# A decoder step on one core: six early feed-forward units instead of seven, loaded in wider rows, in a new order

## The chip, the cores and the metric

The kernel runs on one core of a Trainium2 chip. Time is device microseconds of one execution. The kernel before took 487.6 us (median of 3 runs, 484.94 to 490.33).

## What is computed

One layer of a hybrid decoder, for a prompt of 256 rows and for 8 samples with one new row each, whose 2048 past keys and values lie in a paged cache. All data is float32.

```python
z = x @ w_in                                   # (1024 -> 3072): q | k | v | B | C | h
att = attend(q, k, v)                          # 8 heads x 64; samples: block-sparse over 16 pages
conv_y = causal_dwconv(gc * h, conv_buf, w_conv)
mix = concat([att, gb * conv_y]) @ w_out
x1 = layer_norm(alpha * x + mix, ln1_g, ln1_b)
up = causal_dwconv(x1 @ w_up, ffn_buf, w_fconv)  # (1024 -> 2 x 2816), a and g
f = (silu(a) * g) @ w_down
y = layer_norm(alpha * x1 + f, ln2_g, ln2_b)
```

A sample attends to its best 3 of 8 blocks of 256 past positions. The kernel scores all 2048 positions and masks the blocks that lose, so it reads the whole cache of the 8 samples: 128 pages of keys and 128 pages of values, 256 KB each.

## The kernel before

Each engine runs a hand-written list of instructions in order, tied to the others by semaphores; nothing is moved at build time. Engines are PE (matmul), DVE and ACT (vector and activation work), POOL, and SP, which issues most transfers, in order, each after its own waits.

**Keys.** DVE multiplies the keys of four pages by a sample's query (`multiply(j)`, j from 0 to 31) and sums them (`reduce(j)`); ACT sums the fourth page of most groups (`sum_products(j)`). `scan(j)` is multiply j + 1 and reduce j. Four SBUF slots hold the keys; `load_keys(b, s)` waits until the slot has been read. Meanwhile PE computes the projection in 24 tiles (`z_tile`), the prompt's attention (`head_...`), rows of k and v (`kv_rows`), and the own-key scores (line 1413: one matmul that waits for DVE's `own_products`, with four ACT copies behind it at line 663).

**Values.** A value group v (0 to 31, four pages, 1 MB) is loaded by four DMAs of 256 KB in 2 KB rows and used by PE in four column-packed matmuls (`values(b, s)`, line 1467). Seven homes in SBUF hold them; `HOMES` names the home of each, and `load_values(v)` waits (`s_vused`) until the group that was there before has been used. From value 9 on, homes 0 to 5 are in turn, in this order: 0, 4, 1, 5, 2, 3, 0, 4, 1, 5, 2, 0, 1, 2, 3, 4, 5, 0, 1, 2, 3, 4, 5.

**Softmax of the samples.** It runs in two halves of four samples: gate sums on PE, penalties on DVE and PE, maxima, shift, exponentials on ACT, sums and denominators, then the weights `sample_weights(b)` that `values(b, ...)` needs. `sample_outputs(b)` (PE, four transposes), `masked_values(b)` and `sample_columns(b)` (DVE) fold a sample's result.

**Mix and first normalisation.** `mix_tile(m)` and `residual(m)` give the prompt's residual rows; PE turns them, DVE takes statistics (line 1029), POOL the inverse deviation, ACT normalises row tile 0 (line 722) and DVE row tile 1 (line 1044); PE turns them back (line 1546) and ACT scales them into x1 (line 729).

**Feed-forward.** The 22 units are 128 columns of a and 128 of g each (1 MB of w_up). The first E = 7, the early units, run in plain float32 for the prompt rows only, between the values: `early_half(u, a)` is eight matmuls (line 1242), then `early_scaled` and `silu` (ACT), `early_convolved` and `gated` (DVE). Each is loaded by two DMAs in 512 B rows. The other NL = 15, the late units, split weights and activations into a high and a low part, for prompt and samples together: 48 matmuls a unit (`up_tiles`, lines 1632 to 1634), behind `up_high` (ACT) and `low` (DVE). For the samples' rows the early units are done later in groups of two units (line 1616), each group copied by ACT (line 772) and turned. Between early and late stands the samples' own chain: the sample mix on PE (line 1592), copies, row sums (line 1602), statistics, normalisation, turns, the sample groups. Then come the late units, the down projection in eight tiles and the second normalisation.

The order of the loads on SP around the last keys (lines 418 to 434) and of PE between x1 and the sample mix (lines 1548 to 1587) is what the change rewrites most.

## Time and profile before

| what | value |
|---|---|
| runs shown | 490.33, 487.60, 484.94 us (median 487.6) |
| profiled execution | 488.61 us, of which 486.8 us span |
| busy, share of the span | PE 432.3 us (89%), DVE 294.7 (61%), ACT 184.4 (38%), POOL 84.1 (17%) |
| DMA | 124.85 MB, 256 GB/s over the span |

The span is the time from the first to the last instruction of the profiled execution. A row of the trace gives start and length in us, engine, source line, operation, what it writes and reads, and how many instructions the row merges; in square brackets stands how long the engine was idle before it and what ended that wait. Matmuls are pipelined: rows of PE overlap a little at their ends, so start to start is the better measure. The granted clock of TensorE is 1.00 at 2.4 GHz and 0.50 at 1.2 GHz. A DMA share above 1 means that the 16 DMA engines had overlapping packets throughout.

### The profile page before, as it was taken

Reading aid. Unit: us, or ns where it says so; the run is one execution under the profiler, and the core shown is the slowest. Engines: PE = TensorE matmul, PEld = TensorE weight load, DVE = VectorE, ACT = ScalarE, POOL = GpSimd, SP = SyncE. Lnnn points to the kernel's source line nnn. Section 1 sums busy time; section 2 is a strip of 40 time slices with the busy share of each in tenths; the row PEclk is TensorE's granted clock in tenths of the full one; section 3 lists DMA queues with packets and bytes.
Section 4 is the critical chain, followed back from the end, with each engine's and each line's share of the span. In section 5 each row is a group of like instructions: output and inputs, shape, how many; then the busy total and the mean of one; then the engine's idle time right before and its main releaser. Section 6 shows DMA issues by size and latency. Waiting matters only on the chain. (4 is left out here: it accounts for less than half of the span.)

```text
span 486.8 us, 8294 instructions
## 1 busy us (share of the span) xinstructions
PE 432.3 (89%) x2951; PEld 352.1 (72%) x2951; DVE 294.7 (61%) x367; ACT 184.4 (38%) x713; POOL 84.1 (17%) x115
## 2 busy tenths in 40 slices
PE   5999969989899993799968797999999996999990
PEld 5678847866767761467524375999999996999990
DVE  0567769999989878526122245257777767243527
ACT  1566446764455433412001122245555553333300
POOL 1003000795120000000000240352122115000002
PEclk9999989999999998799979999899999998999996
DMA  8999998996959999999999963066666684576302
GB/s 306 339 326 386 396 387 312 340 337 196 398 188 374 386 395 355 335 339 340 356 363 357 367 186 88 1 174 174 174 174 179 183 223 119 153 205 170 87 1 89
DMA packets 115791, 124.85 MB, mean 256 GB/s; under 512 B 5866, under 2 KB 74291, under 8 KB 115704
## 3 DMA queue, kind: packets, MB, share of 16 engines
q1 hardware_dynamic: 108454, 107.55, 69.0%
q10 hardware_dynamic: 7296, 16.78, 9.6%
q8 instruction: 23, 0.38, 0.3%
q14 instruction: 18, 0.15, 0.1%
HBM read 121.90 MB, written 2.61 MB: 256 GB/s over the span
## 5 line engine op out<-in xcount | busy, mean ns | idle before, releaser
L1086 DVE TENSOR_TENSOR wlo<-KV,whi 128x2048 fp32r<-128x2048 f32 (+1 forms) x23 | 59.5, 2588 | 68.4 <-ACT whi L751 36.9
L1296 PE MATMUL ps<-xT,wring 128*128 128x264 f32 x384 | 92.5, 396 | 0.0
L837 DVE TENSOR_TENSOR qk<-KV,qk 128x2048 f32<-128x2048 f32 x32 | 74.0, 2315 | 26.9 <-DMA KV<-in_cache_k 17.1
L1296 PEld LDWEIGHTS ps<-xT,wring 128*128 128x128 f32 x384 | 73.2, 194 | 15.9 <-issue 4.0
L582 ACT ACTIVATE qk<-qk 128x64 f32<-128x64 f32 x224 | 53.8, 242 | 42.3 <-DVE qk L837 42.3
L1632 PE MATMUL ps<-x1h,whi 128*128 128x264 f32 x240 | 68.9, 287 | 0.4
L1634 PE MATMUL ps<-x1h,wlo 128*128 128x264 f32 x240 | 68.0, 283 | 0.0
L1633 PE MATMUL ps<-x1l,whi 128*128 128x264 f32 x240 | 68.0, 283 | 0.0
L845 DVE TENSOR_REDUCE T<-qk 128x24 f32<-128x1536 f32 (+1 forms) x32 | 58.0, 1812 | 0.0
L1632 PE MATMUL ps<-fh,whi 128*128 128x264 f32 x176 | 50.9, 289 | 4.7 <-POOL fl L545 4.7
L1633 PE MATMUL ps<-fl,whi 128*128 128x264 f32 x176 | 50.6, 288 | 0.0
L1634 PE MATMUL ps<-fh,wlo 128*128 128x264 f32 x176 | 50.5, 287 | 0.0
L1632 PEld LDWEIGHTS ps<-x1h,whi 128*128 128x128 f32 x240 | 45.2, 188 | 1.8 <-issue 1.7
L1633 PEld LDWEIGHTS ps<-x1l,whi 128*128 128x128 f32 x240 | 45.2, 188 | 0.0
L1634 PEld LDWEIGHTS ps<-x1h,wlo 128*128 128x128 f32 x240 | 45.0, 188 | 0.0
L751 ACT ACTIVATE whi<-KV 128x2048 fp32r<-128x2048 f32 x15 | 28.7, 1915 | 39.5 <-PE ps L1634 39.5
L1066 DVE SCALAR_TENSOR_TENSOR U<-ps,stT,U 128x255 f32<-128x255 f32 (+1 forms) x88 | 36.2, 473 | 9.7 <-ACT uptail L741 9.7
L582 ACT ACTIVATION_READ_ACCUMULATOR qk<-qk 128x1 f32 x224 | 41.9, 187 | 0.0
L1632 PEld LDWEIGHTS ps<-fh,whi 128*128 128x128 f32 x176 | 33.9, 193 | 4.9 <-issue 4.9
L1633 PEld LDWEIGHTS ps<-fl,whi 128*128 128x128 f32 x176 | 33.9, 193 | 0.0
L1634 PEld LDWEIGHTS ps<-fh,wlo 128*128 128x128 f32 x176 | 33.7, 192 | 0.0
L756 ACT ACTIVATE whi<-KV 128x2816 fp32r<-128x2816 f32 x8 | 20.4, 2554 | 29.2 <-PE ps L1634 29.2
(198 smaller groups left out, 596.6 us busy)
## 6 DMA issues: line engine op xcount, KB each, us to landing
KV<-in_cache_k SPq DMA_DIRECT2D x128, 256.0 KB, 6.6
KV<-in_cache_v SPq DMA_DIRECT2D x60, 256.0 KB, 4.8
KV<-in_w_ffn_up SPq DMA_DIRECT2D x30, 512.0 KB, 5.2
wring<-in_cache_v SPq DMA_DIRECT2D x56, 256.0 KB, 5.3
wring<-in_w_in ACTq DMA_DIRECT2D x6, 2048.0 KB, 14.4
KV<-in_w_ffn_down SPq DMA_DIRECT2D x8, 1408.0 KB, 7.0
zbuf<-in_cache_v SPq DMA_DIRECT2D x12, 256.0 KB, 6.2
zbuf<-in_w_ffn_up SPq DMA_DIRECT2D x6, 512.0 KB, 8.8
```

The lines of the kernel that those rows point to most:

```text
L582: ins = nc.scalar.activation(x, x, ACT.Copy, accum_out=T[:, b // 4, GP * s + GD, b % 4 * NH + h:b % 4 * NH + h + 1])
L751: nc.scalar.activation(whi[s][:, 0:UNIT], w2[s][:, 0:UNIT], ACT.Copy).then_inc(s_hi, 1)
L756: nc.scalar.activation(whi[s], w2[s], ACT.Copy).then_inc(s_hi, 1)
L837: nc.vector.tensor_tensor(prod[:, j % 2, :].rearrange("p (g d) -> p g d", g=GP), kv[:, s], q, ALU.mult).then_inc(s_kused, 1)
L845: nc.vector.tensor_reduce(dst, prod[:, j % 2, 0:n * DA].rearrange("p (g h d) -> p g h d", h=NH, d=DH), AX.X, ALU.add).then_inc(s_red, 1)
L1066: nc.vector.scalar_tensor_tensor(out, bank[:, 0:n], tap(u + a * FT, k), out, ALU.mult, ALU.add)\
L1086: nc.vector.tensor_tensor(wlo[s][:, 0:n], w2[s][:, 0:n], whi[s][:, 0:n], ALU.subtract).then_inc(s_lo, 1)
L1296: ins = nc.tensor.matmul(ps[:, z_bank(n), 0:R], w[:, k, i * P:(i + 1) * P], xT[:, k, :], start=k == 0, stop=k == KT - 1)
L1632: nc.tensor.matmul(out, wh[k], xh[k], start=k == 0, stop=False)
L1633: nc.tensor.matmul(out, wh[k], xl[k], start=False, stop=False)
L1634: ins = nc.tensor.matmul(out, wl[k], xh[k], start=False, stop=k == n - 1)
```

## The change

The first four early units are loaded as one block of 4 MB in four DMAs of 1 MB with 2 KB rows (`load_quad`), units 4 and 5 as a pair in two DMAs of 1 MB with 1 KB rows (`load_pair`). The first quarter of the block is issued after the key load (5, 0), the second in the place of value 8, the third and fourth behind the last keys and ahead of value 8; the pairs follow values 24 and 27. E becomes 6 and NL 16: what was early unit 6 becomes a late unit. On DVE `residual(7)` and the statistics stand ahead of `multiply(31)`, and both last key sums behind the normalised rows. The second softmax is put between early units on DVE, ACT and PE. The own-key matmul and its copies move from behind `z_tile(9)` to behind `kv_rows(2)`. The sample groups become three. PSUM banks of the down projection and semaphore counts follow the new parity.

```diff
@@ early units: homes in SBUF
-E = 7
+E = 6
+QUAD = 4
+ES = E // 2
...
-        early_home = [zbuf[:, UNIT:2 * UNIT], zbuf[:, 2 * UNIT:3 * UNIT], zbuf[:, 0:UNIT], qk[:, 0, 0:UNIT],
-                      qk[:, 0, UNIT:2 * UNIT], wring[:, 0, 0:UNIT], wring[:, 0, UNIT:2 * UNIT]]
-        early = [h.rearrange("p (k a n) -> p k a n", k=KT, a=2) for h in early_home]
+        quad_home = [qk[:, 0, 0:UNIT], zbuf[:, UNIT:2 * UNIT], zbuf[:, 2 * UNIT:3 * UNIT], zbuf[:, 0:UNIT]]
+        quads = [h.rearrange("p (k n) -> p k n", k=KT // 2) for h in quad_home]
+        pairs = [wring[:, 0, a * UNIT:(a + 1) * UNIT].rearrange("p (k n) -> p k n", k=KT) for a in range(2)]
+        def early(u, k, a):
+            if u < QUAD:
+                return quads[2 * a + k // 4][:, k % 4, u * P:(u + 1) * P]
+            return pairs[a][:, k, (u - QUAD) * P:(u - QUAD + 1) * P]
@@ SP: loads
-            def load_early(u):
-                if u < 2:
+            def load_quad(i):
+                a, k = i // 2, i % 2 * 4
+                if i == 0:
+                    sp.wait_ge(s_kused, 4 * SLOTS)
+                elif i < 3:
...
-                elif u == 2:
+                else:
                     sp.wait_ge(s_vused, 7)
-                elif u < 5:
-                    sp.wait_ge(s_kused, NS * SLOTS)
-                else:
-                    sp.wait_ge(s_mix, KT)
-                for a in range(2):
-                    sp.dma_start(early[u][:, :, a, :], wup[:, :, u * P + a * FF:u * P + a * FF + P]).then_inc(s_eu[u], 16)
+                sp.dma_start(quads[i], wup[:, k:k + 4, a * FF:a * FF + QUAD * P]).then_inc(s_eu[i], 16)
+            def load_pair(a):
+                sp.wait_ge(s_mix, KT)
+                first = a * FF + QUAD * P
+                sp.dma_start(pairs[a], wup[:, :, first:first + 2 * P]).then_inc(s_eu[4 + a], 16)
...
             load_keys(5, 0, ids)
+            load_quad(0)
...
-            load_values(8, ids_v)
+            load_quad(1)
             load_keys(7, 3, ids)
-            load_early(0)
+            load_quad(2)
+            load_quad(3)
+            load_values(8, ids_v)
             load_values(9, ids_v)
             load_values(10, ids_v)
             load_values(11, ids_v)
-            load_early(1)
...
-                    if v in (12, 14, 17, 20, 24):
-                        load_early(2 + (12, 14, 17, 20, 24).index(v))
+                    if v in (24, 27):
+                        load_pair((24, 27).index(v))
@@ ACT: own scores after kv_rows(2) instead of after z_tile(9); second softmax
-            exponentials(1)
-            nc.scalar.activation(idle, nhalf[:, 0:1], ACT.Silu)
...
-            for u in range(5):
+            early_scaled(0)
+            early_scaled(1)
+            exponentials(1)
+            nc.scalar.activation(idle, nhalf[:, 0:1], ACT.Silu)
+            silu(0)
+            silu(1)
+            for u in range(2, E - 2):
                 early_scaled(u)
                 silu(u)
@@ DVE: residuals, statistics, key sums; second softmax
             residual(6)
+            residual(7)
             scan(29)
-            residual(7)
-            multiply(31)
             dve.wait_ge(s_n1, KT)
...
-            reduce(30)
+            multiply(31)
             dve.wait_ge(s_rstd, 1)
...
+            reduce(30)
             reduce(31)
             masked_values(1)
             sample_weights(3)
...
+            gate_penalties(1)
+            token_max(1)
+            early_convolved(0)
+            max_diagonal(1)
             masked_values(2)
+            shifted_scores(1)
+            early_convolved(1)
+            probability_sums(1)
+            denominators(1)
+            own_weights(1)
             sample_weights(4)
-            early_convolved(0)
             gated(0)
+            gated(1)
             sample_columns(1)
@@ PE: early units and values
-            gate_sums(1)
-            values(2, 1)
-            penalties(1)
-            values(2, 2)
-            values(2, 3)
             pe.wait_ge(s_x1, KT)
...
             early_half(0, 0)
+            value_range(9, 11)
+            gate_sums(1)
+            early_half(0, 1)
+            penalties(1)
+            value_range(11, 12)
+            early_half(1, 0)
             max_rows(1)
...
+            value_range(16, 19)
+            early_half(2, 1)
+            value_range(19, 20)
+            sample_outputs(2)
+            value_range(20, 22)
+            early_half(3, 0)
+            sample_outputs(3)
+            value_range(22, 25)
+            early_half(3, 1)
+            value_range(25, 28)
+            sample_outputs(4)
+            value_range(28, 32)
+            sample_outputs(5)
+            sample_outputs(6)
+            early_half(4, 0)
+            sample_outputs(7)
+            early_half(4, 1)
...
-            for i in range(4):
-                units = range(2 * i, min(2 * i + 2, E))
+            for i in range(ES):
+                units = range(2 * i, 2 * i + 2)
```

SP, around the load of the last keys. KV is the key slots (and value homes 0 to 3), wring with in_cache_v is value homes 4 and 5, zbuf with in_w_ffn_up is an early unit; ISA rows only compute an address. Before: value 8, the last keys, early unit 0, value 9.

```order
L325 TENSOR_LOAD pt
L332 ISA
L332 DMA wring<-in_cache_v 128x512
...
L332 DMA KV<-in_cache_k 128x512
L385 DMA zbuf<-in_w_ffn_up 128x8x128 x2
L332 ISA
L332 DMA KV<-in_cache_v 128x512
```

With the change: the second quarter, the last keys, two quarters, value 8.

```order
L333 TENSOR_LOAD pt
L391 DMA zbuf<-in_w_ffn_up 128x4x512
L340 ISA
L340 DMA KV<-in_cache_k 128x512
...
L391 DMA zbuf<-in_w_ffn_up 128x4x512 x2
L340 ISA
L340 DMA wring<-in_cache_v 128x512
```

What moved: value 8 (wring) stood ahead of the last keys and now stands behind them and two more megabytes of w_up.

PE, from value 8 (the first row) through the turns of the normalised rows (ident, rows) to the first early units (catT). Before:

```order
L1467 MATMUL ps<-wring,Pw 32x512 x4
L1246 MATMUL ps<-ident,rows 128x128 x16
L1358 MATMUL ps<-ones,T 32x1 x16
L1467 MATMUL ps<-KV,Pw 32x512 x4
L1369 MATMUL ps<-alibi,ident 128x512
L1371 MATMUL ps<-penx,ones 128x512
L1467 MATMUL ps<-wring,Pw 32x512 x4
L1467 MATMUL ps<-KV,Pw 32x512 x4
L1242 MATMUL ps<-catT,zbuf 128x256 x8
L1246 MATMUL ps<-ident,smax 32x128
L1467 MATMUL ps<-wring,Pw 32x512 x4
```

With the change:

```order
L1481 MATMUL ps<-wring,Pw 32x512 x4
L1260 MATMUL ps<-ident,rows 128x128 x16
L1256 MATMUL ps<-catT,qk 128x256 x4
L1256 MATMUL ps<-catT,zbuf 128x256 x4
L1481 MATMUL ps<-KV,Pw 32x512 x4
L1481 MATMUL ps<-wring,Pw 32x512 x4
L1372 MATMUL ps<-ones,T 32x1 x16
L1256 MATMUL ps<-catT,zbuf 128x256 x8
L1383 MATMUL ps<-alibi,ident 128x512
L1385 MATMUL ps<-penx,ones 128x512
L1481 MATMUL ps<-KV,Pw 32x512 x4
```

What moved: the first early half stands directly behind the turns, and gate sums, penalties and values 9 to 11 stand between early halves; value 8 is still ahead of the turns.

PE, the end of the values (KV and wring with Pw), sample outputs (ident, OM) and the last early halves ahead of the sample mix (wo_att, xsP). Before:

```order
L1467 MATMUL ps<-KV,Pw 32x512 x12
L1246 MATMUL ps<-ident,OM 128x128 x4
L1242 MATMUL ps<-catT,qk 128x256 x8
L1467 MATMUL ps<-KV,Pw 32x512 x4
L1467 MATMUL ps<-wring,Pw 32x512 x8
L1246 MATMUL ps<-ident,OM 128x128 x4
L1242 MATMUL ps<-catT,wring 128x256 x8
L1246 MATMUL ps<-ident,OM 128x128 x4
L1242 MATMUL ps<-catT,wring 128x256 x8
L1592 MATMUL ps<-wo_att,xsP 32x512 x8
```

With the change:

```order
L1256 MATMUL ps<-catT,zbuf 128x256 x8
L1481 MATMUL ps<-wring,Pw 32x512 x4
L1481 MATMUL ps<-KV,Pw 32x512 x8
L1260 MATMUL ps<-ident,OM 128x128 x4
L1481 MATMUL ps<-KV,Pw 32x512 x8
L1481 MATMUL ps<-wring,Pw 32x512 x8
L1260 MATMUL ps<-ident,OM 128x128 x8
L1256 MATMUL ps<-catT,wring 128x256 x8
L1260 MATMUL ps<-ident,OM 128x128 x4
L1256 MATMUL ps<-catT,wring 128x256 x8
L1617 MATMUL ps<-wo_att,xsP 32x512 x8
```

What moved: no early half stands between values 25 and 31 any more, and two sample outputs stand behind value 31 ahead of the last two halves.

## Rows read from the trace of the kernel before

**Rows 1.** Page: busy us, share, instructions; costliest group of ACT.

```profile
PE 432.3 (89%) x2951; PEld 352.1 (72%) x2951; DVE 294.7 (61%) x367; ACT 184.4 (38%) x713; POOL 84.1 (17%) x115
...
L582 ACT ACTIVATE qk<-qk 128x64 f32<-128x64 f32 x224 | 53.8, 242 | 42.3 <-DVE qk L837 42.3
```

**Rows 2.** Windows: stretch, its length, busy us by engine, clock, DMA share, GB/s.

```profile
core 0: us, PE busy (x) PEld busy (x) DVE busy (x) ACT busy (x) POOL busy (x), PEclk, DMA share, GB/s
110.00:120.00 10.00, 9.70 (x39) 6.67 (x39) 9.79 (x20) 5.17 (x28) 4.95 (x9) 1.00 0.58 197
189.00:278.50 89.50, 73.28 (x428) 43.60 (x427) 34.45 (x70) 15.61 (x48) 2.40 (x5) 0.91 1.07 352
312.00:401.30 89.30, 88.92 (x720) 87.60 (x720) 60.43 (x82) 44.87 (x84) 24.74 (x37) 1.00 0.64 174
234.00:238.00 4.00, 4.00 (x24) 2.89 (x23) 0.00 (x0) 0.46 (x2) 0.00 (x0) 1.00 1.05 386
277.00:280.50 3.50, 2.37 (x19) 1.12 (x16) 2.00 (x5) 0.42 (x1) 3.26 (x7) 1.00 1.20 301
69.70:75.00 5.30, 5.29 (x13) 4.26 (x14) 3.23 (x2) 1.58 (x13) 0.00 (x0) 0.50 1.05 386
249.00:256.00 7.00, 5.58 (x17) 3.20 (x18) 0.00 (x0) 0.00 (x0) 0.00 (x0) 0.51 1.08 358
256.00:278.50 22.50, 17.89 (x114) 9.47 (x113) 6.60 (x14) 2.64 (x8) 1.68 (x4) 1.00 1.06 368
```

**Rows 3.** Timeline of PE, 204 to 290 us.

```profile
204.09 1.13 PE L1369 MATMUL ps<-alibi,ident 128*128 128x512 f32 x2 [0.94 <-DVE penx L894]
...
238.31 1.06 PE L1467 MATMUL ps<-KV,Pw 128*32 128x512 f32 x8
239.30 3.72 PE L1242 MATMUL ps<-catT,qk 128*128 128x256 f32 x16
...
250.41 1.94 PE L1467 MATMUL ps<-KV,Pw 128*32 128x512 f32 x8 [2.13 <-DMA KV<-in_cache_v]
252.28 5.52 PE L1242 MATMUL ps<-catT,qk 128*128 128x256 f32 x16
...
278.49 1.07 PE L1467 MATMUL ps<-wring,Pw 128*32 128x512 f32 x8 [1.13 <-DMA wring<-in_cache_v]
279.49 0.66 PE L1246 MATMUL ps<-ident,OM 128*128 128x128 f32 x4
...
287.42 1.92 PE L1592 MATMUL ps<-wo_att,xsP 128*32 128x512 f32 x16
```

**Rows 4.** Timeline: last keys on DVE, value 8 and turns on PE, x1 on ACT.

```profile
189.04 2.29 DVE L837 TENSOR_TENSOR qk<-KV,qk 128x2048 f32<-128x2048 f32 x1 [1.21 <-DMA KV<-in_cache_k]
...
190.00 1.59 PE L1467 MATMUL ps<-wring,Pw 128*32 128x512 f32 x8
197.35 3.65 PE L1246 MATMUL ps<-ident,rows 128*128 128x128 f32 x16 [5.76 <-ACT rows L722]
...
198.05 3.75 ACT L729 ACTIVATE catT<-ps,lnT 128x256 f32<-128x256 f32 x8 [0.84 <-PE ps L1246]
```

**Rows 5.** Line 332 from 141.3 to 143.3 us: issue to landing of value 1.

```profile
DMA to landing us min/median/max: 2.8/3.3/4.1
```

**Rows 6.** Timeline of ACT: copies of the last two sample groups.

```profile
309.59 0.28 ACT L772 ACTIVATE ev<-ps 128x128 f32<-128x128 f32 x1 [1.47 <-PE ps L1616]
311.31 0.28 ACT L772 ACTIVATE ev<-ps 128x128 f32<-128x128 f32 x1 [1.44 <-PE ps L1616]
```

**Rows 7.** Timeline: tile 9, own-key matmul, first key row copy, first gate sums.

```profile
61.46 3.83 PE L1296 MATMUL ps<-xT,wring 128*128 128x264 f32 x16
69.71 0.69 PE L1413 MATMUL ps<-ownT,ones 128*128 128x64 f32 x2 [4.43 <-DVE ownT L880]
...
79.69 0.57 ACT L594 ACTIVATE rows<-ps 128x512 f32<-128x512 f32 x1
...
108.87 1.15 PE L1358 MATMUL ps<-ones,T 128*32 128x1 f32 x32 [1.25 <-issue]
```

More of the change, by code:

```diff
@@ L672, in _ @@
             kv_rows(2)
+            act.wait_ge(s_ownps, 1)
+            own = T[:, :, NPAGE, :].rearrange("p x (b t s) -> p t x b s", t=4, s=2)
+            for t in range(4):
+                nc.scalar.activation(own[:, t], ps[:, 4, 16 * t:16 * t + 16].rearrange("p (x b s) -> p x b s", x=2, s=2),
+                                     ACT.Copy).then_inc(s_ownT, 1)
             sum_products(12)
@@ L1418, in _ @@
             kv_rows(2)
+            pe.wait_ge(s_own, 1)
+            nc.tensor.matmul(ps[:, 4, 0:64], ones, ownT.rearrange("p m s -> p (m s)"), start=True, stop=True)\
+                .then_inc(s_ownps, 1)
             head_scores(1)
@@ L1609, in _ @@
             pe.wait_ge(s_xsp, 1)
-            for i in range(4):
-                units = range(2 * i, min(2 * i + 2, E))
+            for i in range(ES):
+                units = range(2 * i, 2 * i + 2)
                 for k in range(KT):
```

107 lines of the change are left out of this document (40 added, 67 removed).

## Prediction, made before the changed kernel ran

> **What bounds the kernel now.** I read the page first: PE is busy for 89% of the span [rows 1], so no engine is short of work on average and the answer lies in which stage PE waits, and for what. I then cut the span into stages [rows 2]. From 312.0 to 401.3 us PE is busy 88.92 of 89.30 us at the full clock: the fifteen late units are PE's own work, 89.3 / 15 = 5.95 us each, and anything added there is paid in full. From 189.0 to 278.5 us the DMA share is above 1 and PE is busy 73 of 89.5 us: this stage is set by transfers. Value 31 is the last to land there, PE waits for it until 278.49, and behind it stand 8.9 us of PE work up to the sample mix at 287.42 [rows 3]. From the sample mix to the first late unit runs a chain of short steps that the change leaves as it is but for its last group.
>
> The transfer stage has a price per megabyte. Where only 2 KB rows move, the queues make 386 GB/s, so 1 MB (1.049 million bytes) takes 2.72 us; where almost only 512 B rows move they make 301 GB/s, 3.5 us [rows 2]. The whole stage gives the price in mixed traffic: from key 31's landing at 189.04 [rows 4] to value 31 at 278.49 went 23 values and seven early units, 89.5 us; less 23 x 2.72 = 62.6 this leaves 26.9 us for seven, 3.85 us for an early megabyte. The Trainium skill (DMA: Bandwidth & Descriptors, Specifications) gives 512 B as the smallest transfer that runs at line rate; by that a 512 B row would cost what a 2 KB row costs, and the pairs below would be 1.2 us cheaper in the sum. The trace does not bear it out: 301 against 386 GB/s.
>
> **What the change takes from the transfers.** Seven megabytes at 3.85 = 27 us become four at 2.72, one of them issued near 109 us, where the DMA share is 0.58 [rows 2] and nothing waits, and two pairs in 1 KB rows. No row shows 1 KB rows; they lie between 2.72 and 3.85, I take 3.3. In the stage that is 2 x 2.72 + 2 x 3.3 = 12.0 us (the second block goes where value 8 went, ahead of key 31, megabyte for megabyte), so 15 us less, of which value 8 takes back 2.7 by moving into the stage. Whether that reaches the end depends on PE and on when value homes come free, in three steps.
>
> **Step 1, the start of the early units.** Residual 7, the statistics and multiply 31 change places on DVE. Before, multiply 31 ran at 189.04, the statistics behind it, and the turns of the normalised rows began at 197.35 [rows 4]. Now the statistics run ahead of multiply 31; ACT must still sum key 31's products, eight steps of 0.24 us [rows 1], ahead of its normalise, and they wait for multiply 31, so rows are ready about 1.2 us sooner, near 196.2. But PE's queue holds value 8 ahead of those turns, and value 8 is now issued after two blocks: 189.04 + 3 x 2.72 = 197.2. Its four matmuls take 1.0 us at the full clock and 1.6 at the lower one, as at 190.00 [rows 4]. The turns begin at 198.2 to 198.8 instead of 197.35; I take 1.0 us later. The bounds are 1.2 us sooner (value 8 in time) and 2 us later. The turns end at 202.0, x1 is complete 0.8 later, at 202.8.
>
> **Step 2, PE up to value 19.** Before, 201.0 (end of the turns) to 239.37 (end of value 19) held six early halves, values 9 to 19, the second softmax's matmuls and two sample outputs [rows 3]: 38.4 us, nearly all busy (the longest wait is 0.94 us). The change does the same work in another order, with one sample output (0.6 us) later. Interleaving the softmax hides DVE's steps, but PE had other work there before too, so it saves only that 0.94 us, which a new wait of value 16 for its weights (behind the second denominators) gives back. So value 19 ends at 202.8 + 38.4 - 0.6 = 240.6, 1.2 us later than before.
>
> **Step 3, the transfers behind value 19.** SP issues in order and each value waits until the one before it in its home has been read. Homes go 13, 19, 22, 28 for one slot, so value 22 and all behind it cannot be issued before value 19 has been read, here at 240.6. Before, the queue stayed full meanwhile, with early units issued between values; now those lie in front and the queue has run dry. A first quarter into an idle queue lands 2.8 us after its issue [rows 5], of which 0.7 is its own time, so data flows from 240.6 + 2.1 = 242.7. Behind stand ten values and two pairs: 10 x 2.72 + 2 x 3.3 = 33.8 us. Value 31 lands at 276.5, 2.0 us sooner than the 278.49 of before. Of the 15 us saved 2 arrive; the rest is an idle queue between 197 and 243.
>
> Behind value 31 PE now has the value (1.0), three sample outputs (1.9) and two halves (2 x 3.65, a row's 3.72 less its overlap with the next), 10.2 us [rows 3]: 286.7 at the full clock. But from about 257 to 276 PE gets one value (1.0 us of work) each 2.7 us. The granted clock fell to 0.51 in 249 to 256 [rows 2] after two such waits; then a half took 5.52 instead of 3.72 and a value 1.94 instead of 1.06 [rows 3]. I add 2.4 us (bounds 0 and 3.6): the sample mix starts at 289.1, 1.7 us later than before.
>
> **The rest.** One late unit more: +5.95. The early samples' groups fall from four to three; the copies of the last two stood 1.72 us apart [rows 6]: -1.7. The own-key matmul moves from behind tile 9 to behind the copied key rows. It ended a PE wait of 4.4 us (65.3 to 69.7), after which tile 10 ran at clock 0.50 [rows 2, 7]. But PE's next kv_rows step waits for ACT's copy at 79.69 [rows 7] in either order. Tiles 10 and 11, 3.7 us each, now end at 73.7 and PE waits from there to 80.3: the wait only moves, and the fall of the clock with it, onto tile 12, which nothing covers. That costs 0.5 us for the moved matmul and up to 2.5 us of slow clock; the gate sums' wait of 1.25 us at 108.87 [rows 7] takes that much back. Value 1's load and the keys behind it on SP wait for the last tile. I take +1.0, bounds 0 and 3. The larger semaphore counts, other PSUM banks and register changes cost nothing.
>
> **Sum.** +1.0 (tiles) + 1.7 (sample mix) - 1.7 (groups) + 5.95 (late unit) = +6.95 us. Against the profiled execution's 488.6 us (span 486.8 and 1.8 around it) that is 495.5; the median of the runs shown is 1.0 lower, so 494.5.
>
> **Rivals.** (a) *The same, without the clock and the tile loss*: the waits in 257 to 276 are mostly 1.7 us each, and from 256 to 278.5 before, where PE was busy 17.9 of 22.5 us with waits between, the granted clock stayed at 1.00 [rows 2]. Then -2.4 and -1.0: 491.1, within 1%. (b) *The relief arrives, faster*: if values 22 to 31 were there in time, PE would go from 240.6 through 12 values, four halves and six sample outputs, 12 + 14.6 + 3.6 = 30.2 us, and start the sample mix at 270.8, 16.6 sooner; with -1.7 and +5.95 that is 475. It needs the queue to be refilled sooner: for a gain of 1% value 31 must land by 268, so value 19 must have been read by 232, 8.5 us sooner than in step 2. For it: 15 us fewer transfers. Against it: the chain of homes, and step 2 is all PE work. (c) *More waits*: value 8 and the softmax late together with a slow first half, 2 to 4 us on top: 497 to 499.
>
> **Chances.** Forecast 0.55 (its own range 491.5 to 498), (a) 0.25, (b) 0.10, (c) 0.10. The runs before spread from 484.9 to 490.3, so a change within 1% (482.7 to 492.5) can hardly be told from none. The forecast but its lowest part and (c) are slower, (a) the same. The range 487.5 to 499 takes in the forecast, (a) and the bounds of pairs, clock and tiles; it leaves out (b) and the worst of (c).
>
> **What would show it.** Value 8 waited for until 197; a PE wait of 6 us before the own-key matmul; the DMA share well under 1 between 220 and 243; each of values 25 to 31 waited for; clock near 0.5 at 265 to 280; sample mix at 287 to 291; three sample groups, 1.7 us apart; sixteen late units of 5.95. A sample mix before 283 would prove the forecast wrong, through step 2 or 3.

## The result, and the profile after

The changed kernel took 494.5 us (median of 4 runs, 492.09 to 497.26), the kernel before 487.1 beside it (median of 4, 484.94 to 490.33): ratio 1.0161, 95% interval 1.0114 to 1.0208. It is slower by more than 1%, as forecast; the forecast time was 494.5. The profiled execution took 494.46 us with a span of 492.7, which is 5.9 more than the span of the execution whose rows stand above.

Page of the changed kernel, busy time of each engine:

```profile
PE 435.2 (88%) x2934; PEld 353.2 (72%) x2934; DVE 296.6 (60%) x368; ACT 185.4 (38%) x714; POOL 83.0 (17%) x115
```

Its windows (columns as in [rows 2]): three pieces of the stretch of the values, that stretch as a whole, and the late units:

```profile
215.00:245.00 30.00, 29.06 (x176) 18.50 (x174) 13.43 (x33) 4.98 (x12) 0.00 (x0) 1.00 0.71 231
220.00:235.00 15.00, 14.06 (x88) 8.84 (x85) 6.67 (x17) 3.66 (x8) 0.00 (x0) 1.00 0.67 216
262.00:280.00 18.00, 11.99 (x51) 3.09 (x52) 1.38 (x3) 0.00 (x0) 6.07 (x12) 0.51 1.10 357
189.00:278.50 89.50, 69.28 (x393) 37.27 (x393) 28.39 (x58) 14.07 (x44) 7.00 (x10) 0.82 0.94 325
311.40:406.60 95.20, 95.03 (x769) 93.66 (x768) 64.41 (x88) 48.03 (x90) 22.81 (x37) 1.00 0.65 175
```

From 189 to 278.5 us the DMA share was 1.07 [rows 2] and is 0.94 now, and nearly all that was saved shows as a gap: 0.71 between 215 and 245 us, and 0.67 between 220 and 235, with PE busy 14.06 of 15 us at the full clock. Between 262 and 280 us the transfers are back at 1.10, PE has work for less than 12 of 18 us, and the granted clock is 0.51. The late units took 95.20 us for sixteen, 5.95 each.

Timeline of PE, changed kernel (compare [rows 3, 4]):

```profile
195.28 1.94 PE L1481 MATMUL ps<-wring,Pw 128*32 128x512 f32 x8 [13.22 <-DMA wring<-in_cache_v]
197.14 3.68 PE L1260 MATMUL ps<-ident,rows 128*128 128x128 f32 x16
201.67 2.00 PE L1256 MATMUL ps<-catT,qk 128*128 128x256 f32 x8 [0.85 <-ACT catT L742]
...
237.79 1.06 PE L1481 MATMUL ps<-KV,Pw 128*32 128x512 f32 x8
...
247.45 1.06 PE L1481 MATMUL ps<-KV,Pw 128*32 128x512 f32 x8 [1.08 <-DMA KV<-in_cache_v]
251.39 1.41 PE L1481 MATMUL ps<-wring,Pw 128*32 128x512 f32 x8 [2.87 <-DMA wring<-in_cache_v]
252.73 5.02 PE L1256 MATMUL ps<-catT,zbuf 128*128 128x256 f32 x16
...
276.80 1.94 PE L1481 MATMUL ps<-wring,Pw 128*32 128x512 f32 x8 [0.79 <-DMA wring<-in_cache_v]
278.66 1.97 PE L1260 MATMUL ps<-ident,OM 128*128 128x128 f32 x8
280.42 4.75 PE L1256 MATMUL ps<-catT,wring 128*128 128x256 f32 x16
...
289.00 1.92 PE L1617 MATMUL ps<-wo_att,xsP 128*32 128x512 f32 x16
```

The rows are value 8 (a wait of 13.22 us ends with its landing), the turns right behind it, the first part of the first early half, value 19, values 23 and 24, the half behind value 24, value 31, two sample outputs, a half, and the sample mix. Value 31, each of the two outputs and the half behind them take 1.94, about 1.0 and 4.75 us where [rows 3] have 1.07, 0.66 and 3.72.

Timeline of SP, the issue of values 19 to 23 (one row, since nothing else stands between them) and of value 24; then value 22 by itself, from a window that begins behind the issue of value 21:

```profile
221.78 21.58 SPq L340 DMA_DIRECT2D KV<-in_cache_v  x20
244.53 1.96 SPq L340 DMA_DIRECT2D wring<-in_cache_v  x4
```

```profile
239.05 1.88 SPq L340 DMA_DIRECT2D KV<-in_cache_v  x4
```

Value 22 is issued 0.2 us behind the end of value 19 on PE (237.79 + 1.06 = 238.85).

Timeline of ACT, the last two of the three sample groups (compare [rows 6]):

```profile
309.01 0.28 ACT L788 ACTIVATE ev<-ps 128x128 f32<-128x128 f32 x1 [1.41 <-PE ps L1641]
310.76 0.28 ACT L788 ACTIVATE ev<-ps 128x128 f32<-128x128 f32 x1 [1.47 <-PE ps L1641]
```

They stand 1.75 us apart, and the first late unit begins at 311.40, 0.6 us sooner than before.

The start of all this differs from one trace to the next. Value 7's first matmul on PE, which stands at the end of the early part, was at 181.61 us before and at 179.85 after, and lay anywhere from 177.16 to 181.69 in fourteen traces. So the places below are counted from it:

| from value 7 (us) | value 8 | turns | value 19 | value 31 | sample mix |
|---|---|---|---|---|---|
| before | 8.39 | 15.74 | 56.70 | 96.88 | 105.81 |
| after | 15.43 | 17.29 | 57.94 | 96.95 | 109.15 |

Split in this way, the 5.85 us between the two profiled executions (494.46 and 488.61) are: early part -1.76; value 7 to sample mix +3.34; sample mix to the first late unit -2.13 (24.53 to 22.40); late units to the first down product +6.04 (94.19 to 100.23); the rest +0.36.

### The profile page after: what moved, and what is told of

Same layout as the page of the kernel before. It is cut to its first block and busy times, and to the rows that moved or that the text cites. A ratio compares the mean times of both kernels' runs of the same rounds, so it can differ in the third digit from the quotient of the medians.

```text
span 492.7 us, 8259 instructions
## 1 busy us (share of the span) xinstructions
PE 435.2 (88%) x2934; PEld 353.2 (72%) x2934; DVE 296.6 (60%) x368; ACT 185.4 (38%) x714; POOL 83.0 (17%) x115
## 5 line engine op out<-in xcount | busy, mean ns | idle before, releaser
L1095 DVE TENSOR_TENSOR wlo<-KV,whi 128x2048 fp32r<-128x2048 f32 (+1 forms) x24 | 61.8, 2576 | 68.2 <-ACT whi L761 36.2
L1657 PE MATMUL ps<-x1h,whi 128*128 128x264 f32 x256 | 73.8, 288 | 0.2
L1658 PE MATMUL ps<-x1l,whi 128*128 128x264 f32 x256 | 72.7, 284 | 0.0
L1659 PE MATMUL ps<-x1h,wlo 128*128 128x264 f32 x256 | 72.6, 284 | 0.0
L1657 PEld LDWEIGHTS ps<-x1h,whi 128*128 128x128 f32 x256 | 48.2, 188 | 1.7 <-issue 1.4
L1658 PEld LDWEIGHTS ps<-x1l,whi 128*128 128x128 f32 x256 | 48.3, 189 | 0.0
L1659 PEld LDWEIGHTS ps<-x1h,wlo 128*128 128x128 f32 x256 | 48.1, 188 | 0.0
L761 ACT ACTIVATE whi<-KV 128x2048 fp32r<-128x2048 f32 x16 | 30.7, 1916 | 42.3 <-PE ps L1659 42.3
L750 ACT ACTIVATE U<-ps,stT 128x256 f32<-128x256 f32 x12 | 5.0, 470 | 83.8 <-PE ps L1256 83.8
L1481 PE MATMUL ps<-wring,Pw 128*32 128x512 f32 x112 | 17.8, 712 | 18.6 <-DMA wring<-in_cache_v 17.7
```

The source lines that it names most:

```text
L750: nc.scalar.activation(U[:, u % 2, a, :], bank[:, a, :], ACT.Copy, scale=tap(u + a * FT, 2))
L761: nc.scalar.activation(whi[s][:, 0:UNIT], w2[s][:, 0:UNIT], ACT.Copy).then_inc(s_hi, 1)
L1095: nc.vector.tensor_tensor(wlo[s][:, 0:n], w2[s][:, 0:n], whi[s][:, 0:n], ALU.subtract).then_inc(s_lo, 1)
L1481: ins = nc.tensor.matmul(ps[32 * g:32 * g + 32, 6 + b % 2, :], Pw[:, b % 2, GP * s + g, :], home[:, g, :], start=s == 0, stop=s == SLOTS - 1)
L1657: nc.tensor.matmul(out, wh[k], xh[k], start=k == 0, stop=False)
L1658: nc.tensor.matmul(out, wh[k], xl[k], start=False, stop=False)
```

## Experiments

Each ran on a chip beside the kernel before; ratios are to that, with a 95% interval. "The changed kernel" is the one of 494.5 us. The table has the places in each trace, again from value 7; a dash is a value that PE did not wait for.

| run | value 8 | turns | value 19 | value 31 | sample mix |
|---|---|---|---|---|---|
| own-key matmul back | 15.55 | 17.42 | 58.06 | 97.42 | 109.42 |
| value 8 first | 10.23 | 14.09 | 54.70 | 93.36 | 104.19 |
| pairs behind value 21 | 15.08 | 16.95 | 57.60 | 93.63 | 103.00 |
| halves among the last values | 15.30 | 17.17 | 57.81 | - | 102.80 |
| DVE's old order | 15.31 | 17.18 | 59.51 | 98.72 | 110.64 |
| unit 2 behind values 19, 21 | 15.51 | 17.38 | 54.23 | 93.48 | 105.08 |
| pairs behind values 15, 17 | 15.42 | 17.29 | 57.93 | 91.11 | 101.82 |
| three edits | 10.04 | 14.25 | 54.87 | - | 93.82 |
| three edits, own-key matmul back | 10.37 | 14.59 | 56.91 | - | 96.99 |
| three edits, half (2, 1) behind 19 | 10.65 | 14.87 | 53.86 | - | 94.05 |
| 512 B rows | 18.14 | 20.00 | 60.65 | 101.28 | 112.46 |
| extra matmuls | 15.53 | 17.40 | 58.04 | - | 110.87 |

### The own-key matmul put back

```diff
             z_tile(9)
+            pe.wait_ge(s_own, 1)
+            nc.tensor.matmul(ps[:, 4, 0:64], ones, ownT..., start=True, stop=True).then_inc(s_ownps, 1)
             z_tile(10)
...
             kv_rows(2)
-            (the same lines; ACT's four copies move likewise)
```

> The changed kernel with the own-key matmul and its four copies put back behind tile 9, all else as changed. Theory of the prediction (moving it costs about 1.0 us, bounds 0 and 3): with it back, tile 12 runs at the full clock again, value 1 is issued earlier and the kernel is 1 us (0 to 3) faster than the changed one. Rival, from the changed kernel's trace, in which value 1 was issued at 139.60 us and not at 141.36 and the gate sums began without their wait of 1.25 us: the move gained 1.8 us, and with it back the kernel is 1.8 us slower, value 1 issued near 141.4. Second rival: the two executions differ there by chance, and value 1 is issued anywhere from 139 to 142 whatever stands behind tile 9; the time does not move by more than 0.5 us.

496.66 us (6 runs, 496.35 to 497.86), ratio 1.0205 (1.0174 to 1.0237): 2.2 above the changed kernel, with intervals that overlap. The same question on the kernel with three edits, below:

> The three edits together (value 8 ahead of the late blocks, pairs behind values 15 and 17, unit 4's halves among the last values) with the own-key matmul and its copies put back behind tile 9. It asks once more for the price of moving that matmul, on a kernel whose runs spread less. Theory of the prediction: moving it cost 1.0 us (0 to 3), so this kernel is 1 us faster than the three edits alone (480 instead of 481). Rival, from the run of the changed kernel with the matmul put back (496.7 us against 494.5): moving it gained, and this one is 2 us slower (483). Second rival: nothing but chance, within 1 us of 481; the landing of the keys near 70 us, which moved value 7's first matmul between 177.2 and 181.6 us in ten traces, is larger than either.

481.89 us (11 runs, 476.68 to 486.88), ratio 0.9884 (0.9846 to 0.9922), against 480.98 without the edit: no difference clear of noise. Its profiled execution came to the sample mix 3.2 us later than that of the three edits, of which 1.7 us are the first half behind the turns at half clock (5.35 us instead of 3.65). The traces say why the matmul's place does not count. DVE (VectorE) multiplies a group of keys near 70 us, as soon as they have landed. Timeline of DVE, first the changed kernel, then the run with halves among the last values:

```profile
63.36 2.29 DVE L853 TENSOR_TENSOR qk<-KV,qk 128x2048 f32<-128x2048 f32 x1 [0.83 <-DMA KV<-in_cache_k]
69.69 2.29 DVE L853 TENSOR_TENSOR qk<-KV,qk 128x2048 f32<-128x2048 f32 x1 [2.02 <-DMA KV<-in_cache_k]
```

```profile
65.38 2.29 DVE L853 TENSOR_TENSOR qk<-KV,qk 128x2048 f32<-128x2048 f32 x1 [2.56 <-DMA KV<-in_cache_k]
71.80 2.29 DVE L853 TENSOR_TENSOR qk<-KV,qk 128x2048 f32<-128x2048 f32 x1 [2.11 <-DMA KV<-in_cache_k]
```

In the fourteen traces this multiply began between 67.31 and 71.84 us, and value 7's first matmul came 109.5 to 110.4 us behind it in each: 109.84 before, 110.16 after, 109.84 with the matmul put back. So the early part follows DVE's work on the keys, from when those keys land, and the matmul's place costs nothing that shows. PE's wait does move as the prediction has it, ahead of the copied rows, and tile 12 behind it takes 5.53 us where the next tile takes 3.73. Timeline of PE, the changed kernel:

```profile
78.33 1.08 PE L1260 MATMUL ps<-ident,zbuf 128*128 128x128 f32 x4 [3.58 <-ACT rows L607]
...
81.26 5.53 PE L1310 MATMUL ps<-xT,wring 128*128 128x264 f32 x16
```

Where the keys came late the wait is longer, in the run whose keys came at 71.80:

```profile
80.44 1.08 PE L1260 MATMUL ps<-ident,zbuf 128*128 128x128 f32 x4 [6.56 <-ACT rows L607]
```

Before, the same lateness was a wait of 4.43 us at the own-key matmul [rows 7].

### Value 8 ahead of the second and third late blocks

```diff
+            load_values(8, ids_v)
             load_quad(2)
             load_quad(3)
-            load_values(8, ids_v)
```

> The changed kernel with value 8 loaded ahead of the second and third of the late blocks instead of behind them. Theory (step 1 of the prediction): value 8 gates the turns of the normalised rows. In the changed kernel the rows were ready near 193.9 us, but PE stood before value 8 until 195.28 and began the turns at 197.14. With value 8 in front it lands before 192, the turns begin near 194.0, x1 is complete 3 us sooner, value 19 is read 3 us sooner and, since value 22 waits for that, value 31 lands near 274 and the kernel is 3 us faster (491.5 on the scale of 494.5). Rival: the blocks now land later by one value, the first half's second part waits for them, and the transfers behind value 19 are not moved: within 0.7 us of the changed kernel.

492.07 us (4 runs: 487.97, 488.82, 495.32 and 495.61), ratio 1.013 (1.0067 to 1.0193): 2.4 less in the median, too widely spread to tell alone. Its trace is clear. Timeline of PE:

```profile
187.39 1.93 PE L1481 MATMUL ps<-wring,Pw 128*32 128x512 f32 x8 [8.03 <-DMA wring<-in_cache_v]
191.25 3.65 PE L1260 MATMUL ps<-ident,rows 128*128 128x128 f32 x16 [1.92 <-ACT rows L735]
```

Value 8 lands 5.2 us sooner and the turns now wait for ACT's rows: they begin 14.09 instead of 17.29 us behind value 7. Value 19 comes 3.2 us sooner, value 31 3.6, the sample mix 5.0. So value 8 did gate the turns, and that delay went on through value 19's home to value 31, as the theory had it; the last 1.4 us are clock (the halves behind value 31 take 3.62 us each here, against 4.75 and 3.62).

### The pairs in the idle stretch of the queue

```diff
-                    if v in (24, 27):
-                        load_pair((24, 27).index(v))
+                    if v == 21:
+                        load_pair(0)
+                        load_pair(1)
```

> The changed kernel with both pairs loaded ahead of value 22, where the load queue stands still until value 19 has been read, instead of behind values 24 and 27. Theory (step 3 of the prediction): the queue is idle from about 230 to 244 us because value 22 and all behind it wait for value 19's home; two pairs of 3.3 us fit there for nothing. Value 31 then lands 6.6 us sooner, near 270, and the kernel is 5 to 6.6 us faster than the changed one (488 to 489.5). Rival: the transfer of the pairs was not on the path (values 25 to 31 wait for homes that PE frees late), so value 31 lands within 1.5 us of 276.8 and the time moves by less than 1.5 us.

491.43 us (4 runs, 488.62 to 493.92), ratio 1.0109 (1.0061 to 1.0158). From value 19 to value 31 it took 36.03 us instead of 39.01: 3.0 sooner, not 6.6. Timeline of SP:

```profile
234.22 1.05 SPq L396 DMA_DIRECT2D wring<-in_w_ffn_up  x2
237.80 4.60 SPq L340 DMA_DIRECT2D KV<-in_cache_v  x8
```

The pairs were issued only at 234.22, since value 21 ahead of them waits for value 17. A second place:

```diff
-                    if v in (24, 27):
-                        load_pair((24, 27).index(v))
+                    if v in (15, 17):
+                        load_pair((15, 17).index(v))
```

> The changed kernel with the first pair loaded behind value 15 and the second behind value 17. With both pairs behind value 21 the landing of value 31, measured from value 7's first matmul, came only 3.3 us sooner (93.6 instead of 96.95 us) and not 6.6. Theory: value 21 itself waits for value 17's home (read at 232.9 us), so the pairs there could not start until 234 and filled only half of the idle stretch; behind values 15 and 17 they go into the gaps of the queue between 208 and 222 us, value 31 lands near 90.3 from value 7's first matmul, 6.6 us sooner than in the changed kernel, and the sample mix comes 8 to 9 us sooner (100 to 101 instead of 109.2), the clock staying up as it did then. Rival: the transfers behind value 22 take longer as a set than 2.72 us each whatever is taken out, and the landing stays at 93 to 94.

489.46 us (10 runs, 485.14 to 490.12), ratio 1.0036 (1.0000 to 1.0072). From value 19 to value 31: 33.18 us, 5.8 less than in the changed kernel, so a pair cost 2.9 us of the path. The sample mix comes 7.3 us sooner, 1.5 of it by the clock. The relief was there; it had been put where the queue was full.

The earlier run gives the clock's price, too. In it PE came to value 31 at the full clock and did the same work behind it:

```profile
272.57 1.06 PE L1482 MATMUL ps<-wring,Pw 128*32 128x512 f32 x8 [1.75 <-DMA wring<-in_cache_v]
273.57 1.09 PE L1261 MATMUL ps<-ident,OM 128*128 128x128 f32 x8
274.50 3.62 PE L1257 MATMUL ps<-catT,wring 128*128 128x256 f32 x16
...
281.94 1.92 PE L1618 MATMUL ps<-wo_att,xsP 128*32 128x512 f32 x16
```

From value 31 to the sample mix it is 9.37 us here and 12.20 in the changed kernel: 2.83 us of half clock.

### Unit 4's halves among the last values

```diff
             sample_outputs(4)
-            value_range(28, 32)
+            early_half(4, 0)
+            value_range(28, 30)
+            early_half(4, 1)
+            value_range(30, 32)
             sample_outputs(5)
             sample_outputs(6)
-            early_half(4, 0)
             sample_outputs(7)
-            early_half(4, 1)
```

> The changed kernel with the two halves of unit 4 among the last values, where PE waits (ahead of value 28 and ahead of value 30), instead of behind value 31. Theory: transfers set the landing of value 31 (276.8 us in the changed kernel), PE has 5 us of waits between values 28 and 31, and the 8.4 us of the two halves behind it (4.75 and 3.62) are paid in full only because of where they stand; the clock also stays up. The sample mix then starts near 281.5 instead of 289.0, and the kernel is 6 to 8 us faster than the changed one (487 to 488.5). Rival: behind the last sample outputs a chain of ACT and DVE steps, which a half covered, becomes bare, and a late pair holds up the values behind it: gain under 3 us.

489.91 us (10 runs, 486.42 to 491.26), ratio 1.0056 (1.0026 to 1.0085): 4.6 less than the changed kernel. The sample mix comes 6.35 us sooner in the trace; a bare chain does appear behind the last outputs, as the rival said, but it is short. Timeline of PE:

```profile
278.23 1.94 PE L1481 MATMUL ps<-wring,Pw 128*32 128x512 f32 x16
280.11 1.09 PE L1260 MATMUL ps<-ident,OM 128*128 128x128 f32 x8
282.33 0.63 PE L1260 MATMUL ps<-ident,OM 128*128 128x128 f32 x4 [1.14 <-DVE xsP L983]
284.13 1.92 PE L1618 MATMUL ps<-wo_att,xsP 128*32 128x512 f32 x16 [1.17 <-DVE xsP L1130]
```

Two waits of 1.14 and 1.17 us stand where 8.4 us of halves stood.

### VectorE's old order around key 31

```diff
             residual(6)
-            residual(7)
             scan(29)
+            residual(7)
+            multiply(31)
             (statistics)
-            multiply(31)
+            reduce(30)
            (shift, normalised rows)
-            reduce(30)
             reduce(31)
```

> The changed kernel with VectorE's old order around key 31 (its multiply ahead of the statistics, key 30's sum between the statistics and the shift), all else as changed. Theory (step 1 of the prediction): the rows become ready about 1.2 us later or a little more, but PE stands before value 8 until after that anyway, so the turns do not move: from value 7's first matmul to the sample mix 109.2 us, as in the changed kernel, within 0.5. Rival: the rows and not value 8 set the turns; then that distance grows by 1.2 to 3 us. The run also shows how far the early part, which is left as in the changed kernel, moves from one execution to the next: value 7's first matmul was at 177.6 to 181.6 us in the five traces so far.

494.96 us (5 runs, 493.51 to 498.8), ratio 1.016 (1.0107 to 1.0212): as the changed kernel. The turns stay at 17.18 us behind value 7, so DVE's new order gained nothing where it stands. The profiled execution lost 1.6 us on the way to value 19, all in the first half:

```profile
202.09 3.40 PE L1256 MATMUL ps<-catT,qk 128*128 128x256 f32 x8 [1.38 <-ACT catT L742]
205.28 2.22 PE L1256 MATMUL ps<-catT,zbuf 128*128 128x256 f32 x8
```

In the changed kernel the two parts of this half took 2.00 and 1.89 us. The clock was half there; why in this execution and not in the other, no run tells.

### Unit 2 behind values 19 and 21

```diff
-            early_half(2, 0)
             denominators(1)
             sample_outputs(1)
-            value_range(16, 19)
-            early_half(2, 1)
-            value_range(19, 20)
+            value_range(16, 20)
             sample_outputs(2)
+            early_half(2, 0)
             value_range(20, 22)
+            early_half(2, 1)
```

> The changed kernel with unit 2's two halves on PE behind value 19 and behind value 21 instead of ahead of values 16 and 19; no transfer is moved in program order. Theory (steps 2 and 3 of the prediction): value 22 and all behind it wait until PE has read value 19; with 7.4 us of halves no longer ahead of it value 19 is read near 231.5 us instead of 238.9, value 22 is issued 7 us sooner, value 31 lands 6 to 7 us sooner, the halves fill waits, and from value 7's first matmul to the sample mix it takes 101 to 103 us instead of 109.2. The kernel is 6 to 8 us faster than the changed one. Rival: values 20 to 22 are not yet there when PE comes to them (their transfers, not the home, set their landing), so the waits only move ahead and the gain is under 2 us.

492.44 us (10 runs, 485.5 to 494.57), ratio 1.0108 (1.0065 to 1.0151). Value 19 came 3.7 us sooner, not 7.4: without the half in front, PE waited for VectorE's sums, and the clock fell behind that wait. Timeline of PE:

```profile
229.39 0.41 PE L1397 MATMUL ps<-msum,ones 128*128 128x32 f32 x2 [1.67 <-DVE msum L935]
...
232.50 1.95 PE L1481 MATMUL ps<-KV,Pw 128*32 128x512 f32 x8
```

Value 31 came 3.5 us sooner and the sample mix 4.1. So the half did hide the softmax, and the theory's size was wrong; its law held. From value 19 to value 31 it took 39.25 us, against 39.01 in the changed kernel, 39.36 with the own-key matmul back, 38.66 with value 8 first and 39.21 with DVE's old order: whatever moves value 19 moves value 31 by the same amount, as long as the transfers between them stay.

### 512 B rows at the same places

```diff
-                sp.dma_start(quads[i], wup[:, k:k + 4, a * FF:a * FF + QUAD * P]).then_inc(s_eu[i], 16)
+                for u in range(QUAD):
+                    c = a * FF + u * P
+                    sp.dma_start(quads[i][:, :, u * P:(u + 1) * P], wup[:, k:k + 4, c:c + P]).then_inc(s_eu[i], 16)
```

(and the pairs in two transfers each in the same way)

> The changed kernel with every block of four loaded in four transfers of 512 B rows and every pair in two, at the same places in the queue; the bytes and their homes are the same. Theory (the price per megabyte of the prediction: 2.72 us in 2 KB rows, 3.85 in 512 B rows): two blocks stand between key 31 and value 8, so value 8 lands 2.3 us later (17.7 us behind value 7's first matmul instead of 15.4), the turns and value 19 go with it, value 31 lands 39 us behind the reading of value 19 as before plus 0.8 us for each pair, and the kernel is 2.5 to 4 us slower than the changed one (497 to 498.5). Rival (a row of 512 B already moves at the full rate): value 8 lands within 0.5 us of the changed kernel's and the time is the same.

497.55 us (4 runs, 495.53 to 499.31), ratio 1.0234 (1.0190 to 1.0279): 3.1 above the changed kernel. Value 8 lands 2.7 us later (forecast 2.3), and from value 19 to value 31 it takes 40.63 us, 1.6 more (forecast twice 0.8). Timeline of PE, this run:

```profile
196.83 1.93 PE L1485 MATMUL ps<-wring,Pw 128*32 128x512 f32 x8 [15.94 <-DMA wring<-in_cache_v]
```

The theory counted the two blocks between key 31 and value 8. The second quarter stands in the same full queue ahead of key 31, and it moves in this stretch too. Packets of this run from 177.5 us to the landing of value 8, then the window of that stretch and the same one in the changed kernel:

```profile
DMA packets 8031, 6.24 MB, mean 324 GB/s; under 512 B 378, under 2 KB 6522, under 8 KB 8030
```

```profile
177.50:196.80 19.30, 3.39 (x24) 1.98 (x23) 15.25 (x18) 5.13 (x33) 2.80 (x1) 0.69 1.11 324
```

```profile
178.70:195.30 16.60, 3.38 (x28) 2.01 (x27) 13.41 (x15) 5.13 (x33) 2.80 (x1) 0.75 1.05 387
```

The 6522 - 378 = 6144 packets of 512 B are three megabytes. So a megabyte in 512 B rows takes about 0.9 us (2.7 / 3) more than in 2 KB rows, in the middle of the other traffic, and 0.8 more (1.6 / 2) than in the 1 KB rows of the pairs; the theory's 1.13 was too high and its count too low. It is the rate of the transfers and not their larger number on SP: the DMA share is above 1 in both windows, at 324 and 387 GB/s. The Trainium skill (DMA: Bandwidth & Descriptors, Specifications) gives 512 B as the smallest transfer at line rate; the trace does not agree.

### Extra matmuls in the last waits

```diff
+            def busy(n):
+                for i in range(n):
+                    nc.tensor.matmul(ps[:, 2, 0:NPR], ident, x1T[:, 0, 0:NPR], start=True, stop=True)
...
+            value_range(22, 24)
+            busy(8)
+            value_range(24, 25)
             early_half(3, 1)
+            value_range(25, 26)
+            busy(5)
             (likewise 5 behind values 26, 28, 29 and 30, and 12 behind sample_outputs(4))
```

> The changed kernel with extra matmuls on PE (a 128x128 identity against 256 columns of x1, into the bank of unit 2, which is free by then; their result is not used) in the waits for values 24 to 31: eight ahead of value 24, five or twelve ahead of each of values 26 to 31. Nothing else is changed, no transfer is moved. It measures the clock term of the prediction (2.4 us, bounds 0 and 3.6) by itself. Theory: the granted clock falls to half between 262 and 283 us because PE has 1.0 us of work in each 2.7; with the waits filled it stays at 1.00, value 31 still lands 39.0 us behind the reading of value 19, the work from value 31 to the sample mix takes 9.4 us (as where the pairs came early) instead of 12.2, and the half behind value 24 takes 3.7 instead of 5.0; the kernel is 2.8 us faster than the changed one (491.7). Rival (the clock does not depend on these waits, or the fillers hold up the values as much as they gain): value 31 to the sample mix stays at 12, time within 1 us of 494.5 or above.

497.23 us (6 runs, 495.74 to 500.92), ratio 1.0201 (1.0157 to 1.0245): slower, since the fillers were too many. One of these matmuls took 0.47 us (3.72 for eight), so five of them outlasted the wait and PE reached value 31 4.5 us late (it did not wait for it). The price of the clock shows all the same. Windows and timeline of PE:

```profile
262.00:270.00 8.00, 8.00 (x43) 6.11 (x43) 1.29 (x2) 0.00 (x0) 0.00 (x0) 1.00 1.07 377
```

```profile
253.39 3.72 PE L1256 MATMUL ps<-catT,zbuf 128*128 128x256 f32 x16
...
280.90 1.07 PE L1481 MATMUL ps<-wring,Pw 128*32 128x512 f32 x8
...
290.27 1.92 PE L1633 MATMUL ps<-wo_att,xsP 128*32 128x512 f32 x16
```

With PE busy the clock stays at 1.00, the half behind value 24 takes 3.72 instead of 5.02 us, and from value 31 to the sample mix it is 9.37 us again: the same transfers, and 2.83 us less behind them. The Trainium skill (TensorE: Matmul & The Clock Gate, Loop structure matters more than you think) says that a long wait for a transfer between matmuls makes PE go cold and that matmuls should stay back to back; the traces of these two kernels agree, 0.51 with the waits and 1.00 without them.

The waits alone do not settle it, though. With the pairs behind value 21 the last values came as far apart, with waits of 1.15 to 1.75 us in front of values 28 to 31, and the clock stayed at 1.00. Timeline and window of that run:

```profile
264.42 1.07 PE L1482 MATMUL ps<-KV,Pw 128*32 128x512 f32 x8 [1.15 <-DMA KV<-in_cache_v]
267.05 1.06 PE L1482 MATMUL ps<-KV,Pw 128*32 128x512 f32 x8 [1.56 <-DMA KV<-in_cache_v]
269.75 1.06 PE L1482 MATMUL ps<-wring,Pw 128*32 128x512 f32 x8 [1.64 <-DMA wring<-in_cache_v]
```

```profile
263.30:273.50 10.20, 4.12 (x32) 0.66 (x32) 1.29 (x2) 0.00 (x0) 4.82 (x10) 1.00 1.09 358
```

In the changed kernel and six other runs without halves among the last values the clock did fall there. So the price of the half clock is shown, and that work in the waits keeps the clock up; why such waits lower it in one execution and not in another is not.

### Three edits together

Value 8 first, pairs behind values 15 and 17, unit 4's halves among the last values.

> The changed kernel with three edits together: value 8 ahead of the second and third late blocks, the pairs behind values 15 and 17, unit 4's halves among the last values. Theory: the edits take away three different causes (the start of the early units, the idle queue, bare PE work behind value 31), so their gains nearly add until transfers and PE are both full: 23 values and two blocks at 2.72 us and two pairs at 3.3 make 75 us behind key 31, PE has about 76 us from the turns to the sample mix; the distance from value 7's first matmul to the sample mix falls from 109.2 to 91 to 95, and the kernel runs in 477 to 482 us, faster than the kernel before. Rival: the three edits shorten the same wait (each alone gave 5.4 to 6.4 us), so together they give little more than one: 99 to 103 us, 487 to 490.

480.98 us (6 runs, 478.03 to 484.17), ratio 0.9899 (0.9853 to 0.9946): 13.5 us below the changed kernel and faster than the kernel before. The sample mix comes 15.3 us sooner; alone the three edits gave 5.0, 7.3 and 6.4, added up 18.6, so they do nearly add. PE no longer waits for values 28 to 31. Then half (2, 1) was moved as well:

```diff
-            value_range(16, 19)
-            early_half(2, 1)
-            value_range(19, 20)
+            value_range(16, 20)
             sample_outputs(2)
+            early_half(2, 1)
```

> The three edits together, and the second half of unit 2 on PE behind value 19 and the third sample output instead of ahead of value 19. Theory: value 22 waits for value 19's home; with 3.7 us of PE work no longer ahead of it value 19 is read 3.7 us sooner, values 23 and 24, which PE waited for 1.5 and 2.5 us with the three edits, are there in time, and the half behind value 24 keeps the full clock (3.7 instead of 4.8 us): 4 to 5 us faster than the three edits alone (476 to 477). Rival: with these waits gone another takes their place at once (values 25 to 31 land 2.9 us apart whatever PE does), gain under 1.5 us.

478.80 us (6 runs, 476.25 to 480.59), ratio 0.9820 (0.9785 to 0.9856): the fastest of all, 2.2 below the three edits, between theory and rival, with intervals that just touch. Its profiled execution ran the first half behind the turns at half clock (5.80 us instead of 3.65), so value 19 came only 1.0 us sooner and the place of the sample mix (94.05) is no better than 93.82.

## Why the prediction was right

The direction, the time and the mechanism held: the relief on the queue does not arrive, because value 22 waits for value 19's home, and the late unit is paid in full. The steps, one by one:

- **Step 1, value 8 gates the turns.** Forecast: value 8 lands at 197.2, which is 15.6 us behind value 7 (181.61 in that trace); measured 15.43. Turns forecast 1.0 us later than before, measured 1.55 (17.29 against 15.74), inside the bounds. Putting value 8 first showed the cause. DVE's new order was worth nothing because of it: with value 8 first, the turns began 3.2 us sooner, as soon as ACT's rows were there.
- **Step 2, PE up to value 19.** Forecast end at 240.6, 59.0 behind value 7; measured 238.85 - 179.85 = 59.0. That it fits so well is luck: the halves began 21.8 us behind value 7 (201.67 - 179.85) where 21.2 was forecast, and the work from there to the end of value 19 took 37.2 us where 37.8 was forecast. The new wait of value 16 is there (0.94 us), as forecast.
- **Step 3, the landing of value 31.** The law held in five traces (38.7 to 39.4 us from value 19 to value 31, and 5.8 less without the pairs). The size was short: from the end of value 19 forecast 35.9 us, measured 276.80 - 238.85 = 37.95. The 2 us lie at the start: values 22 to 24 took 251.39 - 238.85 = 12.5 us, where first landing and three times 2.72 gave 10.3; behind them 25.4 us, as forecast (seven at 2.72 and two at 3.3, 25.6). SP's timeline has 1.17 us between the end of value 23's issues (221.78 + 21.58 = 243.36) and the first of value 24's, with no backlog to cover it; whether that is the cause, no run isolates. The price of a pair was near: 3.3 taken, 2.9 measured, and 512 B rows cost 0.9 us a megabyte more than 2 KB rows, where the forecast's prices (3.85 and 2.72) had 1.13. The queue was not idle from 197 us on, as step 3 has it: the gap lies between 215 and 245 us, and other homes held it up too (value 21 waited for value 17).
- **The work behind value 31.** Forecast 10.2 and 2.4 for the clock, measured 9.37 and 2.83: 12.6 against 12.2. Rival (a) was right on the tiles (below) and wrong on the clock. It pointed to 256 to 278.5 us of the kernel before, where the clock stayed at 1.00 in spite of waits [rows 2]; there halves stood between the values, and with unit 4's halves put among them the clock stayed at 1.00 again (262 to 280 us of that run). With the pairs behind value 21 it stayed at 1.00 through bare waits, though, so the forecast had the price of the clock right, but that it would have to be paid is not shown.
- **The groups and the late unit.** -1.7 and +5.95 forecast, -2.13 and +6.04 measured. The first is less certain than it looks: from the sample mix to the first late unit the thirteen traces with three groups took 21.15 to 24.46 us, at a granted clock there of 1.00 in the shortest and 0.86 in the longest; the -2.13 is taken at 0.93 before and 0.92 after.
- **The tiles: this step failed.** It put +1.0 on the move of the own-key matmul (bounds 0 and 3). The wait moved to the copied rows as foreseen, but the early part follows DVE's work on the keys, not PE: value 7 came 110 us behind the multiply of the keys near 70 us wherever the matmul stood. The term is 0 as far as these runs can tell, and the -1.76 us of the profiled pair is mostly the time at which those keys were there: 69.69 instead of 71.77 us, -2.08, and +0.32 from there to value 7.

So two errors met: +1.0 for the tiles that was not there, and +2.0 in step 3 that was left out. Without the chance in the early part the trace gives +7.61 (3.34 - 2.13 + 6.04 + 0.36), close to the 7.4 between the medians; 6.95 was forecast. That the time came out at 494.5 to the tenth is luck; that it lies in the range is not.

Rival (b), 475 us if the relief arrives, was near what the change had in it once its order was edited: the kernel with four edits, which has the same six units and the same bytes to load, takes 478.8.

## What to carry to other kernels

A transfer taken off a full queue is worth only what the wait behind the next empty home lets through: follow the chain of homes to the engine that frees them, and put the transfers that need no home where the queue stands still. Before an order is judged, look at what stands last on the path behind the last landing, and whether the engine that waits there is kept busy enough to come to it at its full clock. Where the start of the kernel varies from one execution to the next, count places from a fixed event in the same trace.

## What was not expected

- The multiply of one group of keys near 70 us, which waits for their landing, moved by 4.5 us (67.31 to 71.84) between the fourteen traces, each of a kernel of its own but alike up to there save for the own-key matmul, and all that follows moved with it; it is about as much as most edits here are worth. What moves the landing, no run isolates.
- Among values 1.06 us long and 2.7 us apart the clock fell to half in the changed kernel and stayed up in the run with the pairs behind value 21. Where it fell, the two halves behind them took 4.75 and 3.62 us, so it came back only within the first.
- The same half behind the turns ran at the full clock in the changed kernel (2.00 and 1.89 us for its parts) and at half in the run with DVE's old order (3.40 and 2.22), after one wait of 13.22 us in the one and two of 5.00 and 7.06 in the other. The waits do not tell the two apart by themselves: with three edits the half took 3.65 us behind waits of 7.84 and 2.27 us, and with half (2, 1) moved as well 5.80 behind 8.45 and 2.29. This stays open.
